# New key and value rows in the output banks, the low weight parts on VectorE, and the outputs issued by sync, in a hybrid decoder step

## The diff under test

The low parts of the three weight tiles of a turn move from GpSimd to VectorE: one between key turns 9 and 10, one behind the new sample rows, one between the prompt blocks. The new key and value rows are turned in the banks OP and OS (those of the sums of squares and the outputs) instead of T0 and T1, the key rows ahead of the last piece of the value projection. The three stores of key and value rows are issued by sync behind the value pages, where ScalarE issued them. ScalarE rounds two tiles at other places. VectorE divides block 0 ahead of the maximum of block 1, divides block 3 ahead of the next turn's key page 0, and transposes page 1 later. TensorE does pieces 2 to 7 of the gate's projection at other places. The semaphore waits follow.

```diff
--- before.py
+++ after.py
@@ -456,10 +456,18 @@
             for n in range(NPG):
                 if n % 8 == 0:
                     sp.wait_ge(b_scored, 2 * i + n // 8 + 1)
+                if n == NPG - 1:
+
+                    sp.wait_ge(b_t0f, 8 * i + 2)
+                    sp.wait_ge(b_t1f, 8 * i + 2)
                 load_values(pages, n)
                 if n == 7 and not last:
                     sp.wait_ge(b_split, KT + 3 * i + 3)
                     load_w(wkv, (i + 1) * P, 1)
+            cols = bass.ds(i * P, P)
+            sp.dma_start(k_prompt[0].rearrange("(t p) h d -> p t (h d)", p=P)[:, :, cols], KN[:, 0:QB, :]).then_inc(b_kpo, 16)
+            sp.dma_start(v_prompt[0].rearrange("(t p) h d -> p t (h d)", p=P)[:, :, cols], VN[:, :, :]).then_inc(b_vpo, 16)
+            sp.dma_start(k_sample.rearrange("b q h d -> (b q) (h d)")[:, cols], KN[0:NS, QB, :]).then_inc(b_kso, 16)
 
         def next_turn(i, last):
 
@@ -556,24 +564,16 @@
         pool.wait_ge(q_out, KT)
         pool.tensor_copy(QT[:, :], QF[:, 0, 0:SEQ]).then_inc(b_qt, 1)
 
-        def low_b(n, slot):
-            pool.wait_ge(b_high, n + 1)
-            pool.tensor_tensor(WL[:, slot, :, :], WR[:, slot, :, :], WH[:, slot, :, :].bitcast(F32),
-                               ALU.subtract).then_inc(b_split, 1)
-
         def heads(i, last):
             scale_b(1, 6 + 2 * i, G_B)
-            low_b(KT + 3 * i + 2, 1)
             pool.wait_ge(b_rr, i + 1)
             pool.tensor_tensor(KN_T[:, :], KN_T[:, :], RR[:, :], ALU.mult).then_inc(b_normed, 1)
             if not last:
                 scale_b(0, 6 + i, G_KV)
-                low_b(KT + 3 * i + 3, 0)
                 scale_b(1, 7 + 2 * i, G_KV)
                 pool.wait_ge(b_c0, 4 * i + 4)
                 pool.wait_ge(b_c1, 4 * i + 4)
                 pool.tensor_copy(QT[:, :], QF[:, bass.ds(i + 1, 1), 0:SEQ].rearrange("p a n -> p (a n)")).then_inc(b_qt, 1)
-                low_b(KT + 3 * i + 4, 1)
 
         with pool.Fori(0, NB - 1) as i:
             heads(i, False)
@@ -761,32 +761,24 @@
             act.wait_ge(b_ln, i + 1)
             act.activation(RR[:, :], RR[:, :], ACT.Exp, scale=-0.5).then_inc(b_rr, 1)
 
+            act.wait_ge(b_kpo, 16 * i)
+            act.wait_ge(b_vpo, 16 * i)
+            turned0(KN[:, 0:QB, :], PS[:, OP, :].rearrange("p (k n) -> p k n", k=4)).then_inc(b_t0f, 1)
             act.wait_ge(b_proj, KT + 3 * i + 2)
             act.activation(prompt2(VT[:, 0:SEQ]), pr, ACT.Copy)
             act.activation(VT[:, SEQ:TOK], sa, ACT.Copy).then_inc(b_dact, 1)
-
-            act.wait_ge(b_kpo, 16 * i)
-            act.wait_ge(b_vpo, 16 * i)
-            turned0(KN[:, 0:QB, :], PS[:, T0, :].rearrange("p (k n) -> p k n", k=4)).then_inc(b_t0f, 1)
+            turned0(VN[:, :, :], PS[:, OP, :].rearrange("p (k n) -> p k n", k=4)).then_inc(b_t0f, 1)
+            if not last:
+                high_b(KT + 3 * i + 3, 0)
 
             act.wait_ge(b_nbs, i + 1)
             act.wait_ge(b_lp, i)
             for c in range(4):
-                if c == 2:
-                    turned0(VN[:, :, :], PS[:, T0, :].rearrange("p (k n) -> p k n", k=4)).then_inc(b_t0f, 1)
                 ins = act.activation(SS[:, c * 512:(c + 1) * 512], SS[:, c * 512:(c + 1) * 512], ACT.Exp,
                                      bias=TINY[:, 13:14], accum_out=TINY[:, 16 + c:17 + c])
                 ins.then_inc(b_es, 1)
             for g in (0, 2):
                 turned0(PTS[:, 4 * g:4 * g + 4, :], PS[:, T0, :].rearrange("p (k n) -> p k n", k=4)).then_inc(b_t0f, 1)
-            cols = bass.ds(i * P, P)
-            act.wait_ge(b_t0f, 8 * i + 2)
-            act.wait_ge(b_t1f, 8 * i + 1)
-            act.dma_start(k_prompt[0].rearrange("(t p) h d -> p t (h d)", p=P)[:, :, cols], KN[:, 0:QB, :]).then_inc(b_kpo, 16)
-            act.dma_start(v_prompt[0].rearrange("(t p) h d -> p t (h d)", p=P)[:, :, cols], VN[:, :, :]).then_inc(b_vpo, 16)
-            act.dma_start(k_sample.rearrange("b q h d -> (b q) (h d)")[:, cols], KN[0:NS, QB, :]).then_inc(b_kso, 16)
-            if not last:
-                high_b(KT + 3 * i + 3, 0)
 
 
             def block_exp(r):
@@ -815,13 +807,14 @@
             block_exp(0)
             block_exp(1)
             block_turned(0)
+            if not last:
+                act.wait_ge(b_proj, KT + 3 * i + 3)
+                high_b(KT + 3 * i + 4, 1)
             block_exp(2)
             block_turned(1)
             gate_log()
             block_exp(3)
             block_turned(2)
-            if not last:
-                high_b(KT + 3 * i + 4, 1)
             act.wait_ge(b_zm, i + 1)
             act.activation(SZ[:, :], SZ[:, :], ACT.Exp).then_inc(b_ze, 1)
             block_turned(3)
@@ -1087,8 +1080,13 @@
             gk = GAIN[:, G_K:G_K + 1]
             dve.tensor_scalar(prompt2(KN_T[:, 0:SEQ]), pr, gk, None, ALU.mult)
             dve.tensor_scalar(KN_T[:, SEQ:TOK], sa, gk, None, ALU.mult).then_inc(b_ddve, 1)
-            for n in range(8, NPG):
+            for n in range(8, 10):
                 turn_keys(i, n)
+            low_b(KT + 3 * i + 2, 1)
+            for n in range(10, NPG):
+                turn_keys(i, n)
+            dve.wait_ge(b_kso, 16 * i)
+            turned1(KN[0:NS, QB, :], PS[0:NS, OS, 0:P]).then_inc(b_t1f, 1)
 
             dve.wait_ge(b_sfx, (i + 1) * 16)
             dve.wait_ge(b_scored, 2 * i + 2)
@@ -1104,9 +1102,9 @@
             ch.link(dve.tensor_reduce(TINY[:, 14:15], TINY[:, 4:8], AX, ALU.max))
             ch.link(dve.tensor_tensor(ms, TINY[:, 14:15], cq, ALU.add))
             dve.tensor_tensor(TINY[:, 13:14], cq, ms, ALU.subtract).then_inc(b_nbs, 1)
-            dve.wait_ge(b_kso, 16 * i)
-            turned1(KN[0:NS, QB, :], PS[0:NS, T1, 0:P]).then_inc(b_t1f, 1)
-            turned1(VS[:, bass.ds(i * P, P)], PS[0:NS, T1, 0:P]).then_inc(b_t1f, 1)
+            turned1(VS[:, bass.ds(i * P, P)], PS[0:NS, OS, 0:P]).then_inc(b_t1f, 1)
+            if not last:
+                low_b(KT + 3 * i + 3, 0)
 
 
             def block_max(r):
@@ -1148,11 +1146,13 @@
                 turned1(PTS[:, 4 * g:4 * g + 4, :], PS[:, T1, :].rearrange("p (k n) -> p k n", k=4)).then_inc(b_t1f, 1)
             dve.wait_ge(b_es, 4 * i + 4)
             dve.tensor_reduce(LS[:, bass.ds(i, 1)], TINY[:, 16:20], AX, ALU.add).then_inc(b_lp, 1)
+            block_divide(0)
             block_max(1)
-            block_divide(0)
             block_turned(0)
             block_max(2)
             block_divide(1)
+            if not last:
+                low_b(KT + 3 * i + 4, 1)
             block_turned(1)
             block_divide(2)
             block_max(3)
@@ -1161,18 +1161,16 @@
             dve.scalar_tensor_tensor(prompt2(SZ[:, 0:SEQ]), pr, 0.0, prompt2(SZ[:, 0:SEQ]), ALU.min, ALU.subtract)
             dve.scalar_tensor_tensor(SZ[:, SEQ:TOK], sa, 0.0, SZ[:, SEQ:TOK], ALU.min, ALU.subtract).then_inc(b_zm, 1)
             block_turned(2)
+            block_divide(3)
             if not last:
                 turn_keys(i + 1, 0)
-            block_divide(3)
-            if not last:
-                turn_keys(i + 1, 1)
             block_turned(3)
             dve.wait_ge(b_ze, i + 1)
             dve.tensor_tensor(SZS[:, bass.ds(i, 1), :].rearrange("p a n -> p (a n)"), sa, SZ[:, SEQ:TOK], ALU.mult)
             dve.tensor_tensor(prompt2(SZ[:, 0:SEQ]), pr, prompt2(SZ[:, 0:SEQ]), ALU.mult).then_inc(b_sz, 1)
             if not last:
-                turn_keys(i + 1, 2)
-                turn_keys(i + 1, 3)
+                for n in range(1, 4):
+                    turn_keys(i + 1, n)
             assert t1[0] == 8
 
             def low(k):
@@ -1474,6 +1472,19 @@
             sum_squares(OS, slice(SEQ, TOK))
             sum_squares(OP, slice(0, SEQ)).then_inc(b_ss, 1)
             project(1, range(1, KT - 1))
+
+            def rows_turned(src):
+
+                for t in range(QB):
+                    mm = turn(PS[:, OP, t * P:(t + 1) * P], src[:, toks(t)])
+                mm.then_inc(b_t0, 1)
+                turn(PS[0:NS, OS, 0:P], src[:, SEQ:TOK]).then_inc(b_t1, 1)
+                t0[0] += 1
+                t1[0] += 1
+
+            pe.wait_ge(b_ln, i + 1)
+            pe.wait_ge(b_normed, i + 1)
+            rows_turned(KN_T)
             pe.wait_ge(b_turned, NPG * i + NPG)
             project(1, [KT - 1])
             past_scores(1)
@@ -1516,18 +1527,10 @@
                     mm.then_inc(b_po, 1)
 
             project(2, [0, 1])
-            pe.wait_ge(b_taken, 4 * i + 2)
-            pe.wait_ge(b_normed, i + 1)
-            for src in (KN_T, VT):
-                if src is VT:
-                    project(2, [2, 3])
-                free0()
-                free1()
-                for t in range(QB):
-                    mm = turn(PS[:, T0, t * P:(t + 1) * P], src[:, toks(t)])
-                mm.then_inc(b_t0, 1)
-                turn(PS[0:NS, T1, 0:P], src[:, SEQ:TOK]).then_inc(b_t1, 1)
-            project(2, [4])
```

(12 more changed lines are left out.)

## The computation

```python
D_MODEL, SEQ, DEC_BATCH, DEC_SEQ, PAST_LEN, PAGE_SIZE = 1024, 512, 8, 8, 2048, 128
N_HEADS, HEAD_DIM = 16, 64

def _shared_kv(h, g, w_kv, f_bias, g_k):
    N, L, _ = h.shape
    k, v, f = jnp.split(_rmsnorm(h, g) @ w_kv, [D_ATTN, 2 * D_ATTN], axis=-1)
    k = _rmsnorm(k.reshape(N, L, N_HEADS, HEAD_DIM), g_k)
    v = v.reshape(N, L, N_HEADS, HEAD_DIM)
    logf = jax.nn.log_sigmoid((f + f_bias).astype(jnp.float32))
    return k, v, logf

def _fox_attend(q, fq, qpos, k, v, fk, kpos):
    s = jnp.einsum('nqhd,nkhd->nhqk', q, k).astype(jnp.float32) * (HEAD_DIM ** -0.5)
    s = s + (jnp.transpose(fq, (0, 2, 1))[:, :, :, None]
             - jnp.transpose(fk, (0, 2, 1))[:, :, None, :])
    mask = kpos[None, :] <= qpos[:, None]
    s = jnp.where(mask[None, None], s, -jnp.inf)
    p = jax.nn.softmax(s, axis=-1)
    return jnp.einsum('nhqk,nkhd->nqhd', p.astype(v.dtype), v)

def _fox_layer(x, attend, g, w_in, g_q, w_out):
    N, L, _ = x.shape
    q, z = jnp.split(_rmsnorm(x, g) @ w_in, 2, axis=-1)
    q = _rmsnorm(q.reshape(N, L, N_HEADS, HEAD_DIM), g_q)
    o = attend(q).reshape(N, L, D_ATTN)
    return x + (o * jax.nn.silu(z)) @ w_out
```

## Where the time went without the edit

| | |
|---|---|
| time, median of three runs | 928.37 us (925.14 to 931.37) |
| the profiled execution: its time, its span | 924.18 us, 922.4 us |
| TensorE busy (matmuls), share of the span | 837.3 us, 91% |
| VectorE, ScalarE, GpSimd busy | 545.6, 342.4, 217.3 us |
| TensorE's granted clock, mean | 0.989 |
| low part of one weight tile on GpSimd (L561), in the loop | 2,380 ns, 22 times |
| low part of one weight tile on VectorE (L914), ahead of the loop | 1,576 ns, 32 times |
| transpose of one key page on VectorE (L1068) | 1,215 ns, 128 times |
| ScalarE waits for GpSimd's scaled weights (L681) | 51.2 us, 7 times |
| VectorE waits for the past scores (L1096) | 50.5 us, 8 times |

### Profiler output for the unedited kernel

One profiled execution on the slowest core, in us unless ns is written; L12 is line 12 of the kernel. 1 busy time (PEld: TensorE's weight loads), 2 busy tenths in 40 slices (PEclk: granted clock), 3 DMA queues, 4 the chain that ended last, 5 costly groups with the idle time before them and its releaser, 6 DMA issues.

```text
span 922.4 us, 22692 instructions
## 1 busy us (share of the span) xinstructions
PE 837.3 (91%) x8516; PEld 701.5 (76%) x8516; DVE 545.6 (59%) x1039; ACT 342.4 (37%) x728; POOL 217.3 (24%) x130
## 2 busy tenths in 40 slices
PE   3799999999998999698988988889888998897998
PEld 3799999999998899474765756567566675664998
DVE  4745565454436523747758578586695866946642
ACT  4333333332204444335345352452533525245210
POOL 2244333323211022213221321413223132130000
PEclk9999999999999999899999999999999999998999
DMA  7232323322554653298999999999999999994212
GB/s 212 69 88 72 91 70 89 91 68 91 140 137 122 238 178 120 71 365 267 315 370 299 376 349 318 395 317 379 366 329 397 292 381 391 312 402 140 92 46 104
DMA packets 148451, 206.39 MB, mean 224 GB/s; under 512 B 10527, under 2 KB 93136, under 8 KB 147266
## 3 DMA queue, kind: packets, MB, share of 16 engines
q1 hardware_dynamic: 138802, 199.40, 65.1%
q10 hardware_dynamic: 9088, 4.46, 1.6%
q0 software_dynamic: 528, 2.10, 0.8%
HBM read 195.29 MB, written 10.63 MB: 223 GB/s over the span
## 4 chain that ended last, share of the span: by engine, by line
PE 68%; DVE 14%; SPq 7%; issue 5%; DMA 4%; ACT 1%; DVEq 0%; POOL 0%; ACTq 0%; POOLq 0%
PE psum L1294 37%; PE psum L1320 10%; PE psum L1451 7%; DVE page_ring L1068 5%; SPq L387 4%; PE psum L1264 4%; PE psum L1558 3%; DMA page_ring<-in_cache_k 2%; PE psum L1491 1%; PE psum L1513 1%; DVE probs_odd L1138 1%; DMA w_raw<-in_a_w_in 1%; DMA w_raw<-in_a_w_out 1%; DVE tiny L1129 1%; DVE probs L1124 1%
## 5 line engine op out<-in xcount | busy, mean ns | idle before, releaser
L1294 PE MATMUL psum<-xn_high,w_high 128*128 128x256 f32 x992 | 226.8, 310 | 19.8 <-DVE page_ring L1068 16.9
L1294 PE MATMUL psum<-xn_low,w_high 128*128 128x256 f32 x992 | 213.6, 297 | 0.0
L1294 PE MATMUL psum<-xn_high,w_low 128*128 128x256 f32 x992 | 213.5, 297 | 0.0
L1294 PEld LDWEIGHTS psum<-xn_high,w_high 128*128 128x128 f32 x992 | 165.8, 191 | 52.8 <-issue 29.6
L1294 PEld LDWEIGHTS psum<-xn_high,w_low 128*128 128x128 f32 x992 | 168.2, 190 | 0.0
L1294 PEld LDWEIGHTS psum<-xn_low,w_high 128*128 128x128 f32 x992 | 168.1, 190 | 0.0
L1068 DVE STREAM_TRANSPOSE page_ring<-page_ring 128x1024 f32<-128x1024 f32 x128 | 149.5, 1215 | 6.2 <-DMA page_ring<-in_cache_k 5.6
L552 POOL TENSOR_TENSOR w_raw<-w_raw,gains 128x1024 f32<-128x1024 f32 x32 | 60.7, 1898 | 224.7 <-DMA w_raw<-in_b_w_in 213.4
L914 DVE TENSOR_TENSOR w_low<-w_raw,w_high 128x1024 fp32r<-128x1024 f32 x32 | 50.4, 1576 | 77.4 <-ACT w_high L630 77.4
L561 POOL TENSOR_TENSOR w_low<-w_raw,w_high 128x1024 fp32r<-128x1024 f32 x22 | 52.4, 2380 | 131.4 <-ACT w_high L681 131.4
L529 POOL TENSOR_TENSOR w_raw<-w_raw,gains 128x1024 f32<-128x1024 f32 x30 | 61.9, 2063 | 86.9 <-DMA w_raw<-in_a_w_in 86.9
(11 more groups left out here) (243 smaller groups left out, 1431.8 us busy)
## 6 DMA issues: line engine op xcount, KB each, us to landing
page_ring<-in_cache_k SPq DMA_DIRECT2D x256, 256.0 KB, 6.2
page_ring<-in_cache_v SPq DMA_DIRECT2D x128, 512.0 KB, 9.6
w_raw<-in_a_w_in SPq DMA_DIRECT2D x32, 512.0 KB, 4.0
sample_scores<-suffix_scratch SPq DMA_DIRECT2D x8, 1024.0 KB, 12.4
w_raw<-in_b_w_in SPq DMA_DIRECT2D x16, 512.0 KB, 6.0
w_raw<-in_kv_w SPq DMA_DIRECT2D x16, 512.0 KB, 8.9
w_raw<-in_a_w_out SPq DMA_DIRECT2D x4, 1024.0 KB, 4.8
f_broad<-f_scratch SPq DMA_DIRECT2D x8, 512.0 KB, 7.6
```

What stands on the lines that cost most here:

```text
L1294: mm = pe.matmul(PS[:, bank + h, 0:c.stop - c.start], w[:, k, :], x[:, k, c], start=(k == 0 and n == 0), stop=(k == KT - 1 and n == 2))
```

## Timing with the edit

Slower: a run takes 9.1% more time than it did.

The changed kernel took 1013.48 us (median of four runs, 1008.8 to 1016.3) against 928.41 us of the kernel before (four runs): 1.0912 times as long, with a 95% interval of 1.0857 to 1.0967. The profiled execution took 1016.3 us, its span is 1014.5 us. Nearly all of the loss lies in the loop over the head pairs: from its first to its seventh second scores the profiled execution takes 431.1 us, before 352.0.

The account below looks back on a forecast made before the run. The prediction took the filled DMA stream, about 59.5 us a head pair, as the bound: 0 to 1.5 us longer per head, so 0 to 10 us over seven heads, less 3 us in the last, gave 931 us, range 912 to 950.

Parts of the forecast that it names:

- The DMA engines are never idle, so a filled stream holds 59.5 us a head: Head-pair loop: DMA share 1.04 at 358 GB/s and unchanged bytes keep the period of about 59.5 us, whatever the engines save.
- VectorE holds six turns back, and the second scores come 7.6 us later: Behind key turn 9: subtraction waits for weights landing at 573.27; six turns end near 584.8 instead of 577.2 us.
- The backlog of 6 to 10 us drains and the next weights land earlier: While TensorE stands, the queued DMA work of 6 to 10 us drains, giving back part of the 7.6 us per head.
- a forecast of 0 to 1.5: Sum per head: 7.6 us later, less 6 to 10 us of backlog, DMA period as floor: 0 to 1.5 us longer.
- TensorE saves up to 3 us a head in the prompt blocks: Earlier division and moved GpSimd subtractions remove most of TensorE's waits of 1.55 and 1.56 us for first and last blocks' probabilities.

## Looking back

### Why the prediction was wrong

The prediction was 931 us in a range of 912 to 950. Measured were 1013.48 us, 9% over the kernel before.

**The main cause is two delays in series in each head pair (a head, for short), of which each alone costs about 55 us: sync's key loads start late behind the stores, and VectorE holds six key turns back for weights that land late.** With the output stores alone moved to sync the kernel before went from 924.7 to 978.1 us. With the subtraction alone put between key turns 9 and 10 on VectorE it took 982.7 us. Both together, with the rest of the change, gave 1013.5. Undone singly in the changed kernel they gave back 36 us (stores on ScalarE: 977.3) and 28 us (subtraction behind the turns: 985.1). With both answered, by weights loaded seven pages earlier and stores issued behind the page number reads, it took 935.0 us.

How long a head took, from one issue of value pages behind the second scores to the next, and how long the sixteen DMA engines idled in it (one minus their share, summed over steps of 1 us), as means over six heads of each profile:

| kernel | time | a head | DMA engines idle |
|---|---|---|---|
| before | 924.7 us | 58.7 us | 2.0 us |
| before, stores moved to sync | 978.1 us | 66.3 us | 9.5 us |
| before, subtraction between turns 9 and 10 | 982.7 us | 66.8 us | 8.8 us |
| changed | 1013.5 us | 71.9 us | 13.3 us |
| changed, weights loaded earlier, stores behind the reads | 935.0 us | 60.5 us | 3.4 us |

Without its idle time a head is 57 to 59 us in all five: the transfers need that long, and what the delays add is time in which the DMA engines have nothing queued. The two delays do not add up in full: 7.6 and 8.1 us a head alone, 13.2 us together.

- **"The DMA engines are never idle, so a filled stream holds 59.5 us a head": right of the kernel before (58.7 us a head in the mean, 2.0 us of it idle), and wrongly carried over.** It holds only while the stream stays filled. In the changed kernel it moved 10 GB/s for 9 us of a head, and in the one with the stores alone moved it idled for about 7.5 us.
- **The move of the stores had no term in the sum: the first step that failed.** Sync issues loads and stores in one order and reads sixteen page numbers before the next keys, which took 11 us in either kernel. Before, the queued value pages covered the reads. Behind the value pages the last small store held sync for 4.54 us (ScalarE's issue of it took 0.50 us), so that the reads began with a nearly empty queue, and the keys came 22.1 us behind the scores instead of 17.4. Behind the reads the same store took 0.55 us. The Trainium skill ("DMA: Bandwidth & Descriptors", section "Issuing engines are not separate DMA queues") says that spreading issues over engines only saves the sequencer time of starting a DMA, "which is usually small relative to the DMA itself". That the saving is small does not hold here: with 4.54 us on sync for one issue and the reads behind it, the measured cost of the move was 53 us.
- **"VectorE holds six turns back, and the second scores come 7.6 us later": right, and a little short.** The scores ended 19.2 us behind the landing of the weights instead of 9.4, so 9.8 us later. The turns themselves ended 11.0 us behind the landing instead of 3.9, so 7.1 us later: the subtraction was cheaper than estimated (1.22 us for 1.58), the six turns took 6.87 us. What came on top was TensorE's clock. In a stand of 6.12 us the granted clock fell from 1.00 and was 0.50 (the 1.2 GHz level) from 610 to 620 us, and the second scores took 6.37 us where they had taken 4.46. The Trainium skill ("TensorE: Matmul & The Clock Gate", section "What's actually happening") calls the throttled state the default that activity releases; the trace agrees, with 1.00 again from 625 us on, when TensorE had worked without a break since 615.60.
- **"The backlog of 6 to 10 us drains and the next weights land earlier": the second step that failed, and the one that turned a loss of 7.6 us a head into a forecast of 0 to 1.5.** The backlog's size was an estimate that no shown row gives. With the subtraction alone held back, the weights landed 49.1 us behind the scores in one head, where before it was 49.9 (means over six heads: 47.8 and 48.7). The queue did drain, but the next loads don't follow from the queue. Sync issues eight value pages behind the scores, then reads for 11 us, and then issues sixteen key pages that take their own time. That chain begins at the scores, so what delays the scores delays all of it, and of 9.0 us a head that the held turns cost, 0.9 came back. With the stores moved as well, more was given back: the weights landed 53.0 us behind the scores instead of 55.0, and sync got through the eight value pages and the three stores in 10.3 us instead of 12.9 (one head each). Those 2.0 us against 0.9 are one part of why the delays do not add up. The other lies behind the landing: with the stores alone moved the scores came 11.3 us behind the weights instead of 10.0, and in the changed kernel the held turns hid that (18.9 us, and 19.0 with the subtraction alone held).
- **"TensorE saves up to 3 us a head in the prompt blocks": right, and worth nothing that shows.** The two waits of 1.55 and 1.56 us are gone from the trace, and the time rose by 85 us all the same. They lie between the scores and the landing of the weights, where the trace has sync's chain and the DMA engines set the time; no run took this part alone.
- **VectorE's load was no cause.** Loading the weights earlier kept all three subtractions on VectorE in their new places, and with the stores behind the reads the kernel took 935.0 us.

Open is what the last 1% is (935.0 us against 924.7). The trace shows a head 1.8 us longer and 1.4 us more of idle DMA engines in it. What makes it so, the stores' place, the early turning of the key rows or the other moved pieces, was not taken apart. Turning the key rows later in the changed kernel, in which the held key turns hid it, took 1015.2 us and says nothing of that.

### What to carry to other kernels

An engine that issues all DMAs in one order is a chain like any other: write down what it does between two loads, with register reads, and ask whether the queue covers it when anything is put ahead. A DMA share of 1 protects against losses elsewhere only while the queue is filled, so look for the next wait that would empty it. Before work goes into an in-order engine's stream, look up when its operand lands, and what stands behind it: here 1.2 us of work in each of seven heads cost 58 us.

### What was not expected of the hardware

- The issue of one store of 32 KB took 4.54 us on sync behind eight value pages and two larger stores (2.36 to 4.54 us over the eight heads), and 0.55 us when 11 us of reads lay between. ScalarE issued the same store in 0.50 us while the DMA engines were as busy (share 1.03). The time that an issue holds its engine depends on what that engine has issued ahead of it.
- The same subtraction of 128x1024 took 1.22 us on VectorE in the loop of the changed kernel, and 1.72 us (mean of 32) in the first layer, where GpSimd scales tiles in the same stretch; the reason was not tested. Two divisions of 128x128 took 2.16 us while GpSimd subtracted. The first was 1.97 us of that and ended with the subtraction. In the kernel with the stores alone moved, where the same two came half a microsecond behind GpSimd's subtraction, they took 0.48 us.
- Waits in front of the scores cost TensorE twice: the same matmuls took 865.8 us instead of 837.3 at a mean granted clock of 0.934 instead of 0.989.
